# A retention and convolution layer: convolution first, prefix state behind the first merge by token blocks, rows turned by DMA, weights packed as chunks

## The diff under test

- The weights lie in HBM as chunks of 128 x 4096, each partition's 8 x 512 values side by side (`pack`, on the host), and a load copies one chunk.
- The convolution comes first. Its first token block (four tiles) and one tile for the halo are turned by TensorE; the other twelve main tiles are scaled with the modulation as rows (VectorE), shifted (GpSimd) and turned by DMA.
- sh1 and sc1 are made as columns (`col_mm`, 32 matmuls of two columns for a chunk) and as rows (`row_mm0`); the other modulation vectors only as columns.
- The first merge goes token block by token block. Meanwhile prefix rows are loaded, scaled, shifted and put in Y where a block has been used, and turned by DMA into two free slots of the ring.
- `p_k` and `p_m` run behind the merge, with six of the eight blocks of M in PSUM at once; the last two and the starting state come between the first steps of the retention loop. M is summed from the full u, so the correction and the sum of k go. The decay is applied to k on VectorE, not on GpSimd.

```diff
-    w_ada = din("w_ada", [1024, 6144])
+    w_ada = din("w_ada", [12, 128, 4096])
...
         def wchunk(m, r0, c0):
-            return m[r0:r0 + 1024, c0:c0 + 512].rearrange("(kc p) n -> p kc n", p=128)
+            i = r0 // 1024 * 2 + c0 // 512
+            return m[i:i + 1, :, :].rearrange("a p n -> p (a n)")
         def ada(v, n):
             return wchunk(w_ada, 0, v * 1024 + n * 512)
-        def adak(v, kh):
-            return w_ada[kh * 512:(kh + 1) * 512, v * 1024:(v + 1) * 1024].rearrange("(kc p) n -> p kc n", p=128)
-        chunks = [adak(1, 0), adak(1, 1), adak(0, 0), adak(0, 1), wchunk(w_in, 0, 512)]
-        for jg in range(2):
-            chunks += [wchunk(w_in, 0, 4096 + jg * 512), wchunk(w_in, 0, 5120 + jg * 512),
-                       wchunk(w_in, 0, 3072 + jg * 512)]
-        for v in (2, 4, 3):
-            chunks += [ada(v, 0), ada(v, 1)]
-        chunks += [wchunk(w_co, 0, 0), wchunk(w_in, 0, 7168), ada(5, 0), ada(5, 1)]
-        chunks += [wchunk(w_co, 0, 512), wchunk(w_in, 0, 7168 + 512)]
-        chunks += [wchunk(w_in, 0, 1024), wchunk(w_in, 0, 1536), wchunk(w_in, 0, 0), wchunk(w_in, 0, 512)]
+        chunks = [ada(1, 0), ada(1, 1), ada(0, 0), ada(0, 1)]
+        conv_chunks = [[wchunk(w_in, 0, c + jg * 512) for c in (4096, 5120, 3072)] for jg in range(2)]
+        mod_chunks = [ada(v, n) for v in (2, 4, 3, 5) for n in range(2)]
+        chunks += conv_chunks[0] + mod_chunks[0:3] + conv_chunks[1] + mod_chunks[3:8]
+        chunks += [wchunk(w_co, 0, 0), wchunk(w_in, 0, 7168), wchunk(w_co, 0, 512), wchunk(w_in, 0, 7168 + 512)]
+        chunks += [None, wchunk(w_in, 0, 512), None, wchunk(w_in, 0, 1024), wchunk(w_in, 0, 1536), wchunk(w_in, 0, 0)]
         chunks += [wchunk(w_in, 0, 2048), wchunk(w_in, 0, 2560)]
         for jg in range(2):
...
+        C_CONV, C_MOD, C_Y1, C_U, C_WK, C_V, C_Q = (4, 10), (7, 8, 9, 13, 14, 15, 16, 17), ((18, 19), (20, 21)), (22, 24), 23, 25, 27
+        C_OG, C_RO, C_WO, C_FF = 28, 30, 34, 36
+        RELEASED = [0, 1, 2, 3, 7, 8, 9, 4, 5, 6, 13, 14, 15, 16, 17, 10, 11, 12, 18, 19, 20, 21, 22, 24, 27, 23, 25, 26] + list(range(28, 70))
...
+        XM = [(0, 1), (2, 3), (4,)] + [(i, i + 1) for i in range(5, 33, 2)]
+        pre_stage = ((AR[:, 2048:3072], AR[:, 3072:4096]), (scr[1][:, :], scr[2][:, :]))
...
         def x_buf(i):
-            if 6 <= i < 14:
-                return X[:, (i - 2) % 8, :].bitcast(F32)
-            j = x_extra.get(i, (i if i < 6 else i - 14) % 6)
-            return {"G": G_t[:, :], "state": state, "cos": AR[:, 0:1024], "sin": AR[:, 1024:2048]}[j] if j in ("G", "state", "cos", "sin") else scr[j][:, :]
-        def xs_pre(t):
-            return Y[:, t // 2, (t % 2) * 1024:(t % 2 + 1) * 1024]
-        def xs_main(t):
-            if t < 4:
-                return X[:, 2 * t:2 * t + 2, 1536:2048]
...
+        def u_row(t):
+            return Y[:, 4 + (t % 8) // 2, (t % 2) * 1024:(t % 2 + 1) * 1024]
+        def p_row(t):
+            return Y[:, 2 * (t % 4):2 * (t % 4) + 2, (t // 4) * 512:(t // 4 + 1) * 512]
+        g_row, sh_row = scr[5][:, :], scr[6][:, :]
+        junk2 = (AR[:, 0:512].bitcast(BF16), AR[:, 512:1024].bitcast(BF16))
...
+        SQ_AT = {0: 3, 1: 4, 3: 5, 4: 6, 6: 7, 7: 8}
+        SQP_AT = {6: 9, 10: 10, 13: 11, 15: 12, 20: 13, 22: 14, 28: 15, 30: 16}
...
+        TABP_AT = {0: (0, 1), 1: (2, 3), 2: (4, 5), 3: (6, 7), 4: (8,), 5: (9, 10), 6: (11, 12), 7: (13, 14), 8: (15,)}
+        MOD_AT = {6: 0, 8: 1, 10: 2, 19: 3, 21: 4, 23: 5, 25: 6, 27: 7}
...
+                for i in range(5):
                     x_load(i)
-                sp.dma_start(out=predec[:, :], in_=predec_d).then_inc(d_pre, 16)
-                w.wait_ge(wl[slot_of[C_WK]], landed[C_WK])
-                for i in range(4, 16):
-                    if 6 <= i < 14:
-                        w.wait_ge(s_sin, 2)
-                    if i >= 14:
-                        w.wait_ge(s_sc, i - 14 + 1)
+                w.wait_ge(wl[slot_of[4]], landed[4])
+                sp.dma_start(out=scr[7][:, :], in_=brow1_d).then_inc(d_row, 16)
+                sp.dma_start(out=scr[8][:, :], in_=nrow_d).then_inc(d_row, 16)
+                sp.dma_start(out=G_t[:, :], in_=brow0_d).then_inc(d_row, 16)
+                w.wait_ge(wl[slot_of[5]], landed[5])
+                for i in range(5, 9):
                     x_load(i)
-                sp.dma_start(out=flagc[:, :], in_=flag_d).then_inc(d_fc, 16)
-                sp.dma_start(out=convw[:, :], in_=convw_d).then_inc(d_fc, 16)
-                for i in range(16, 24):
-                    w.wait_ge(s_sc, (i - 14 if i < 20 else i - 6) + 1)
+                w.wait_ge(wl[slot_of[6]], landed[6])
+                for i in range(9, 13):
                     x_load(i)
+                sp.dma_start(out=posi[:, :], in_=posm_d).then_inc(d_pos, 16)
+                sp.dma_start(out=invf[:, :], in_=invf_d).then_inc(d_pos, 16)
+                sp.dma_start(out=predec[:, :], in_=predec_d).then_inc(d_dec, 16)
                 sp.dma_start(out=kdec[:, :], in_=kdec_d).then_inc(d_dec, 16)
                 sp.dma_start(out=qdec[:, :], in_=qdec_d).then_inc(d_dec, 16)
-                sp.dma_start(out=mask, in_=mask_d).then_inc(d_dec, 16)
-                x_load(24)
-                w.wait_ge(s_sc, 20)
-                x_load(25)
-                w.wait_ge(s_kd, 48)
-                x_load(26)
-                w.wait_ge(s_rot, 32)
-                x_load(27)
+                for t in range(4, 16):
+                    if t >= 8 and t < 12:
+                        w.wait_ge(s_ua, t - 7)
+                        x_load(t + 5)
+                    w.wait_ge(s_ua, t - 3)
+                    sp.dma_start_transpose(out=X[:, :, t * 128:(t + 1) * 128], in_=u_row(t)).then_inc(mt[t // 4 - 1], 16)
                 w.wait_ge(s_tab, 1)
-                sp.dma_start(out=posi[:, :], in_=posm_d).then_inc(d_pm, 16)
-                w.wait_ge(s_sc, 25)
-                x_load(28)
-                w.wait_ge(s_sc, 26)
-                x_load(29)
-                x_load(30)
-                w.wait_ge(s_me, 8)
-                x_load(31)
+                sp.dma_start(out=posi[:, :], in_=posp_d).then_inc(d_pm, 16)
+                def p_turn(g):
+                    for t in range(4 * g, 4 * g + 4):
+                        w.wait_ge(s_ua, 12 + t + 1)
+                        for h in range(2):
+                            sp.dma_start_transpose(out=u_cols[g % 2][:, 4 * h:4 * h + 4, t % 4 * 128:(t % 4 + 1) * 128],
+                                                   in_=p_row(t)[:, h, :]).then_inc(pt[g % 2], 16)
+                w.wait_ge(s_tab, 16)
+                w.wait_ge(s_sin, 2)
+                x_load(17)
+                x_load(18)
+                w.wait_ge(s_tab, 32)
+                w.wait_ge(s_sin, 4)
+                x_load(19)
+                x_load(20)
+                for k in range(2, 8):
+                    w.wait_ge(s_ua, 12 + 2 * (k - 2) + 2)
+                    x_load(17 + 2 * k)
...
+                def col_mm(s, b, c0):
+                    for a in range(4):
+                        for k in R8:
+                            i = mm(pa[b][:, c0 + 2 * a:c0 + 2 * a + 2], s[:, k, a * 128:(a + 1) * 128], crep[:, k, 0:2], k)
+                    i.then_inc(s_md, 1)
...
+                for n in range(2):
+                    s = use(n)
+                    col_mm(s, 2, 8 * n)
+                    row_mm0(s, n)
+                w.wait_ge(d_bn, 80)
+                for kp in range(4):
+                    for kk in range(2):
+                        for ti in range(4):
+                            w.wait_ge(s_sc, ti + 1)
+                            i = pe.transpose(ptb[4 + kp][:, kk * 512 + ti * 128:kk * 512 + (ti + 1) * 128],
+                                             blk(halves(xs0(ti)), 2 * kp + kk), ident[:, :])
+                    i.then_inc(s_pT, 1)
+                w.wait_ge(s_rc, 1)
+                for n in range(2):
+                    col_mm(use(2 + n), 0, 8 * n)
+                w.wait_ge(s_sc, 5)
+                w.wait_ge(s_rc, 2)
+                for k in R8:
+                    i = pe.transpose(ptb[1][:, k * 128:(k + 1) * 128], xs0(4)[:, k * 128:(k + 1) * 128], ident[:, :])
+                i.then_inc(s_pT, 1)
+                w.wait_ge(s_vm, 2)
+                for n in range(2):
+                    row_mm0(use(2 + n), 2 + n)
                 for n in range(32):
...
-                    w.wait_ge(s_maT, 4 * tb + 4)
-                    w.wait_ge(s_mvT, 4 * tb + 4)
+                        sl.append(C_CONV[jg] + 2)
+                    if tb:
+                        w.wait_ge(mt[tb - 1], 64)
+                    else:
+                        w.wait_ge(s_paT, 4)
...
+                for u in range(32):
+                    tb, j = u // 8, u % 8
+                    jg, jj = j // 4, j % 4
+                    b = y1_bank(u)
+                    s_w, s_g = use(C_Y1[jg][0]), use(C_Y1[jg][1])
```

(183 more changed lines are left out.)

625 lines of the change are left out of this document (196 added, 429 removed).

## What the kernel has to compute

```python
sh1, sc1, g1, sh2, sc2, g2 = jnp.split(silu(c) @ w_ada + b_ada, 6)
u = rmsnorm(x, norm1_w) * (1 + sc1) + sh1
q, k, v, og, cb, cc, cx, ga, gb = jnp.split(u @ w_in, split_points)   # 512 512 1024 1024 and 5 x 1024
ret = groupnorm(retention(rotary(q), rotary(k) * 128 ** -0.5, v))     # 4 heads, chunks of 64, recurrent state
y_ret = (silu(og) * ret) @ w_ret_out
y_conv = (cb * causal_conv3(cc * cx, conv_w)) @ w_conv_out
h = x + g1 * ((sigmoid(ga) * y_ret + sigmoid(gb) * y_conv) @ w_o)
u2 = rmsnorm(h, norm2_w) * (1 + sc2) + sh2
out = rmsnorm(h + g2 * (square(relu(u2 @ w_ff1)) @ w_ff2), final_norm_w)
```

## Baseline

| what | value |
| --- | --- |
| time, median of 3 runs | 1276.42 us (1276.14 to 1277.1) |
| the profiled execution: its own time, its span on the slowest core | 1275.71 us, 1274.2 us |
| spans of the eight cores | 1270.2 to 1274.2 us |
| granted clock of the eight cores, mean | 0.982 to 0.99 |
| busy: TensorE, VectorE, GpSimd, ScalarE | 1208.2, 517.5, 484.9, 412.4 us |
| software DMA queue (the weights) | 67632 packets, 70.26 MB |
| hardware DMA queue of SyncE and ScalarE | 48320 packets, 51.56 MB |
| read from HBM | 175.54 MB |

### One profiled run, no edit

One profiled execution on the slowest core, in us unless ns is written; L12 is line 12 of the kernel. 1 busy time (PEld: TensorE's weight loads), 2 busy tenths in 40 slices (PEclk: granted clock), 3 DMA queues, 4 the chain that ended last, 5 costly groups with the idle time before them and its releaser, 6 DMA issues.

```text
span 1274.2 us, 18108 instructions; the slowest of 8 cores (1270.2 to 1274.2 us)
## 1 busy us (share of the span) xinstructions
PE 1208.2 (95%) x6112; PEld 570.3 (45%) x6112; DVE 517.5 (41%) x966; ACT 412.4 (32%) x715; POOL 484.9 (38%) x501
## 2 busy tenths in 40 slices
PE   2589999999999999999999999999999999999997
PEld 0244544444344455554444444444444444444444
DVE  5556567776322267877116333511001450000145
ACT  2364543222111147667422222334410123330012
POOL 1368000100100069898553222366720237662021
PEclk9879999999999999999999999999999999999999
DMA  9949900965834231114932334999555559746233
GB/s 171 204 136 220 170 6 1 132 90 77 115 51 67 36 57 26 34 27 63 161 96 71 116 108 103 168 196 172 81 89 77 132 127 186 119 70 96 42 100 125
DMA packets 118348, 131.12 MB, mean 103 GB/s; under 512 B 36848, under 2 KB 101360, under 8 KB 118256
## 3 DMA queue, kind: packets, MB, share of 16 engines
q0 software_dynamic: 67632, 70.26, 39.4%
q1 hardware_dynamic: 48320, 51.56, 15.5%
q10 hardware_dynamic: 2304, 8.13, 1.6%
HBM read 175.54 MB, written 16.78 MB: 151 GB/s over the span
## 4 chain that ended last, share of the span: by engine, by line
PE 87%; DMA 4%; DVE 3%; POOL 2%; issue 2%; ACT 1%; DVEq 0%; SPq 0%; POOLq 0%; ACTq 0%
PE PS L507 83%; DMA ring<-w_in 3%; DMA X<-x_pre 1%; PE PS L806 1%; PE PS L795 1%; PE PS L807 1%; PE PS L576 0%; POOL Z L1734 0%; POOL ring L1710 0%; POOL scr L1721 0%; POOL rstd L1715 0%; PE PS L771 0%; PE PS L782 0%; PE PS L768 0%; ACT Y L995 0%
## 5 line engine op out<-in xcount | busy, mean ns | idle before, releaser
L507 PE MATMUL PS<-X,ring 128*128 128x512 bf16 x2560 | 566.4, 379 | 4.7 <-ACT scr L1139 4.2
L507 PEld LDWEIGHTS PS<-X,ring 128*128 128x128 bf16 x2560 | 249.8, 98 | 304.9 <-issue 7.2
L507 PE MATMUL PS<-ring,Z 128*128 128x512 bf16 (+1 forms) x912 | 205.5, 381 | 5.1 <-ACT Z L998 3.5
L507 PEld LDWEIGHTS PS<-ring,Z 128*128 128x128 bf16 x912 | 89.8, 99 | 112.0 <-issue 13.3
L507 PE MATMUL PS<-Y,ring 128*128 128x512 bf16 x512 | 121.4, 382 | 5.1 <-DVE Y L1464 2.8
L1235 ACT ACTIVATE scr<-PS 128x512 f32<-128x512 f32 x128 | 76.1, 596 | 136.1 <-PE PS L507 123.7
L507 PE MATMUL PS<-ring,X 128*128 128x512 bf16 x512 | 117.8, 379 | 0.2
L507 PE MATMUL PS<-ring,Y 128*128 128x512 bf16 (+1 forms) x528 | 113.7, 373 | 0.0
L1662 DVE TENSOR_TENSOR AR<-PS,G_t 128x512 f32<-128x512 f32 x16 | 11.1, 691 | 249.8 <-PE PS L507 249.8
L1860 POOL TENSOR_TENSOR Y<-scr 128x512 bf16<-128x512 f32 x64 | 66.5, 1043 | 37.0 <-ACT scr L1235 32.5
L1860 POOL TENSOR_TENSOR Z<-scr 128x512 bf16<-128x512 f32 x64 | 67.1, 1052 | 34.4 <-ACT scr L1235 34.1
(11 more groups left out here) (182 smaller groups left out, 1290.6 us busy)
## 6 DMA issues: line engine op xcount, KB each, us to landing
ring<-w_ff POOLq DMA_DIRECT2D x32, 1024.0 KB, 15.1
ring<-w_in POOLq DMA_DIRECT2D x17, 1024.0 KB, 21.4
ring<-w_ada POOLq DMA_DIRECT2D x12, 1024.0 KB, 13.0
scr<-x_main SPq DMA_DIRECT2D x23, 512.0 KB, 12.1
scr<-h1s SPq DMA_DIRECT2D x32, 256.0 KB, 4.1
y<-scr ACTq DMA_DIRECT2D x15, 512.0 KB, 4.5
h1s<-scr SPq DMA_DIRECT2D x12, 512.0 KB, 6.0
scr<-x_pre SPq DMA_DIRECT2D x8, 512.0 KB, 13.4
```

Of the source, the lines that this page charges most:

```text
L507: return pe.matmul(out, lhsT, rhs, start=k == 0, stop=k == last)
```

## Measured

The edit cost 6.4% of the run time.

| what | value |
| --- | --- |
| time, median of 4 runs | 1355.89 us (1352.99 to 1366.59) |
| before, beside it | 1276.34 us (1276.14 to 1277.1) |
| ratio | 1.0637, 95% interval 1.058 to 1.0695 |
| the profiled execution: its own time, its span on the slowest core | 1366.59 us, 1365.0 us |
| spans of the eight cores | 1334.0 to 1365.0 us (before 1270.2 to 1274.2) |

The kernel became 80 us slower. The profiled execution of the changed kernel was the slowest of its four: the other three took 1353 to 1356 us.

A forecast was written before the change was run, and what follows sets the result against it. TensorE was taken as starved at the start and full afterwards. The loop would start at 57 + 369 + 20 = 446 us instead of 456 us, and packed weights save 7 us: 1276 - 10 - 7 = 1259 us, range 1238 to 1278.

The forecast's parts named there:

- the scenario on the other side: Turns and x loads collide with weight loads, six turned groups each some 5 us later, clock falls: about 1290 us; slower 0.11.
- Packed weights: Weight loads: packing may shorten the first loads by 5 us and later waits by 2 us.
- the loop itself and the MLP stay: From the retention loop to the end: no change forecast in the loop or MLP, apart from later waits 2 us shorter.
- Start of the convolution: Kernel start: loads take 51 us from 4.7 us; with small tensors the convolution begins at about 57 us, 70 us earlier.
- The bytes: Loads ahead of the convolution: 8.5 MB as stored where the old path had 7 MB, at the same pace.
- Work between the two marks: From the convolution's matmuls (127.4 us before) to the retention loop's first transposes (455.9 us before): 369 us after the change.
- 328.5 + 55 - 15: Old stretch, plus unhidden prefix matmuls, less main transposes (about 5), half the modulation chunks (7) and merge-start waiting (some 3 us).
- New waits: Between convolution start and retention loop: new waits take back 20 us, from second token block, prefix turns and clock.
- the second block: Convolution's second token block: x loads start only near 57 us, with 20 us of convolution as cover; 10 us lost.
- prefix turns: Turns of the third and fourth prefix groups, asked for 12 us ahead, beside weight loads: 6 us lost.
- the clock: Convolution start: the granted clock is still low when the convolution begins, 4 us lost.

## Review

### Why the prediction was wrong

The forecast was 1259 us, a gain of 17 us; measured were 1356 us, a loss of 80 us, outside the range and beyond the 1290 us of the scenario on the other side. That scenario, turns and x loads that collide with weight loads, is the second cause below; the main cause stood nowhere in the forecast.

**The main cause.** The shift that GpSimd adds to the new rows of u, in the chain in front of the convolution, the merge and the prefix, is the main cause. The rows are scaled on VectorE and shifted on GpSimd in float32, and the two slow each other: an add of 128 x 1024 takes 2.8 us on GpSimd (2.3 to 3.3 us), and beside it VectorE's copy of two columns takes 2.3 us instead of 0.17 us, a tap 2.9 us instead of 0.75 us, and the scaling of most prefix rows 3.3 us instead of 1.3 us. VectorE also empties the banks of the convolution and the merge, in order, so TensorE waits. With that add cut to 64 of 1024 columns the retention loop started at 477 us instead of 516 us and the ratio to the kernel before fell from 1.064 to 1.032, some 41 of the 80 us. With the add of the twelve main tiles moved to VectorE and nothing left out it fell to 1.036, but not by this alone: one turn by DMA, which the second token block waits for, was then asked for 0.3 us ahead of three weight chunks instead of 0.1 us behind them and landed in 9.3 us instead of 22.9 us. The Trainium skill, SBUF — State Buffer, section "Who interferes with whom", says that the two engines share a port pair under an exclusive lock: a VectorE instruction with two SBUF inputs contends with a GpSimd instruction that reads SBUF, and a copy, which has one input, can contend in a 2-port mode, where the other engine blocks for the whole instruction. The rows here agree: the copy ended with GpSimd's first add (at 81.1 us), and the tap, which needs 0.75 us alone, 0.6 us behind its second (84.0 and 83.4 us). Which mode the copy ran in no row shows.

**The second cause.** Packed weights were forecast to save 7 us (first loads 5 us sooner, later waits 2 us shorter). Alone in the old kernel they cost 31 us (1309 us), and taken out of the new one they gave back about 15 us (1341 us). The weights themselves did come sooner: in the new kernel the convolution's third chunk was used at 70.3 us, and with the old layout at 80.0 us. What failed is that the forecast gave the layout no price for the x tiles and the turns. Weight packets grew from about 1 KB to 7 to 8 KB: in a window beside three weight chunks 432 packets held 76.5% of 16 engines for 25 us, 0.71 us each, where the old layout gives 0.12 us (6554 packets, 75.4% of 67 us, in the kernel before). A turn beside them landed after 22.9 us instead of 7.7 us and an x tile after 22.8 us instead of 9.5 us. The Trainium skill, DMA: Bandwidth & Descriptors, section "Queues, rings and completion order", says that each DMA engine goes round its queues packet by packet; by that rule a short packet waits for one long one each time round, and the traces agree: the weights themselves became faster while the small packets of the other queue became slower. This also explains the second loss, the waits of 3 to 20 us behind the retention loop that only some cores have. All five kernels with packed weights have them on some core; the kernel before and the two changed kernels with the old layout have none over 2.5 us. The forecast held that "the loop itself and the MLP stay".

**Step by step.**
- Start of the convolution, forecast 57 us: 65 us. The bytes were right: on the slowest core the second chunk of w_in was there at 48 us, the last of the four x tiles at 51.5 us and the halo's tile at 53 us. The forecast let the convolution start 1 us behind the last byte and put at nothing what stands between: scaling, 40 transposes, the products that make sh1 and the halo took TensorE from 51.9 to 65.2 us on core 0.
- Work between the two marks, forecast 328.5 + 55 - 15 = 369 us. One mark was misread: in the kernel before the matmuls from 127.4 us on are still the prefix sum, and the convolution's halo starts at 137.6 us, so 10 us of prefix work stood inside the stretch and leave it. By the matmuls of the new kernel the work is 354 us (174 for the convolution, 110.5 for the merge, 69 from there to the loop), so the term was 15 us too long, 10 of them by the mark, in the direction that made the forecast cautious. The large pieces were sized well: with the add cut short the merge took 110.5 us without waits, which is 512 matmuls at 0.216 us.
- New waits, forecast 20 us (10 for the second block, 6 for prefix turns, 4 for the clock). This is the step that failed. On core 0 the convolution took 234 us from its first wide matmul to the merge where its matmuls need 174 us (768 at 0.216 us, a halo and the eight small modulations), the merge 121 us instead of 110.5 us, and the way from there to the loop 93 us instead of 69 us (256 prefix matmuls and the 14 us that stood there before): 60 + 11 + 24 = 95 us. The second block alone came 29 us late and not 10 us, the third one 5.7 us; TensorE waited 23 us for VectorE in the convolution and the merge and 10 us ahead of the prefix, for which the forecast had nothing. Of the 95 us, 78 us are waits and the other 17 us mostly matmuls behind them at the lower clock (after the longest wait the granted clock was 0.52 for 7 us), where the forecast had 4 us. It priced each stage by its own time, as if the engines were alone.
- The prefix turns, forecast 6 us of wait: 6.0 us. This is in part luck: the turns gained time while TensorE waited 10 us for VectorE ahead of the prefix, and with the add cut short, where that wait was 2.5 us, the wait for a turn was 16.7 us. The volume of the turns was no main cause: with main tiles cut to an eighth and prefix tiles to a quarter the ratio stayed at 1.061, though the loop started 18 us sooner.
- Sum: 8 + 75 (95 instead of 20) - 15 = 68 us to the loop start, 514 us instead of 446 us, as measured on that core. From there to the end the slowest core lost up to 30 us more in the profiled execution and some 20 us more at the median, where the forecast held that nothing changes.

What stays open: how much of the gain with the add cut short is GpSimd's own time and how much VectorE's, since both shrink with it; with the add on VectorE, VectorE is 2 us faster through a pair of tiles although it does 2.4 us more. How much of that kernel's gain comes from its sooner turn was not told apart: the new kernel with the weight chunks asked for behind the turn, and nothing else changed, was not run. How the 31 us of packed weights split between x tiles and turns was not tried; the loop start gives 15 us to the part before it. With the add and the turns cut short and the old layout together the ratio was still 1.007, 1287 us where the forecast had 1259 us, so the new order by itself gained nothing here.

### What to carry to other kernels

Before work moves to an idle GpSimd, look at what VectorE does at that moment: here two adds on GpSimd cost VectorE 4.3 us, and doing them itself cost it 2.4 us, and the price fell on whatever waited for VectorE. A layout that let one queue move longer packets sped up that queue here at the expense of the one with short packets, so measure such a layout alone, and beside the turns and loads that the critical path needs. Look also at which of the two is asked for first: here 0.4 us in the order went with 13.6 us in the landing of one turn. And when a new order asks each stage to be just in time, add up the latencies of the chain that feeds it with both effects in, not its busy times.

### What the runs showed of the hardware

A copy of two float32 columns took 2.3 us on VectorE, and ended with GpSimd's add; without an add beside it it took 0.17 us. Making the source of a 1 MB weight load contiguous cut its landing beside other traffic only from 19.6 to 15.6 us, and stretched a turn beside it from 7.7 to 22.9 us. Asked for 0.3 us ahead of such loads, and not 0.1 us behind them, a turn landed in 9.3 us. In the packed variant of the kernel before, the first x tile, asked for within 7 us, was there only at 41 us, when four weight chunks were through; with 1 KB to 2 KB packets it was there at 18.6 us.
